# Weight matrices stored by the host as one run per partition and transfer, with a new order of groups at the end of the out stage, at the up entry and in the down stage

## The diff under test

The host stores each weight matrix so that a transfer's data for one partition lies in one run: w_ada, w_out and w_down by blocks of 512 columns, w_kv, w_qo and w_up with their two strips of 256 columns side by side, w_cv with its three strips of 128. A unit is then loaded in two transfers along k, of whole rows, also where there were two strips with one transfer each or three strips with one each. In the out stage the last twelve groups run in another order on TensorE (PESEQ: the third column block of tiles 6 to 8 of the list first), while the adds go by OUTSEQ; the first w_up unit is loaded after the add of (5, 3), and the next two after (8, 0) and (8, 3). The early part of the first three groups takes 13 of 16 k-tiles. ScalarE's order is written out, the second norm of a tile one step later. The first up unit begins with the first block for both j, of which only the first four entries of the list of tiles are waited for, and goes by blocks. In the down stage the first column block is taken in parts of 5 and 4 tiles instead of 7 and 2, and the last begins with a part of 3 tiles instead of 2. The products and the bytes read are the same.

```diff
 OUTSEQ = [(0, 0), (0, 3), (1, 0), (0, 1), (1, 3), (1, 1), (0, 2), (1, 2)] + [(_i, _nb) for _i in range(2, 7) for _nb in range(4)]
-OUTSEQ += [(7, 2), (7, 0), (8, 2), (7, 1), (7, 3), (8, 0), (8, 1), (8, 3)]
+OUTSEQ = OUTSEQ[:24] + [(6, 2), (6, 0), (6, 1), (6, 3), (7, 2), (7, 0), (7, 1), (7, 3), (8, 2), (8, 0), (8, 1), (8, 3)]
+PESEQ = OUTSEQ[:24] + [(6, 2), (7, 2), (8, 2)] + [_g for _g in OUTSEQ[24:] if _g[1] != 2]
+PEBANK = {_g: _n % 6 if _n < 27 else [3, 4, 5, 0][(_n - 27) % 4] for _n, _g in enumerate(PESEQ)}
 TAIL = len(OUTSEQ)
 MISC2_AT = 13
-MEAN_AT, PASS1_AT, PASS2_AT, NORM2_AT, LN2T_AT = {}, {}, {}, {}, {}
-for _i, _t in enumerate([(7, 8, 9, 10, 13), (8, 10, 11, 13, 16), (12, 14, 15, 16, 18), (16, 17, 18, 19, 22), (20, 21, 22, 23, 26),
-                         (24, 25, 26, 27, 30), (28, 29, 30, 31, 33), (33, 34, 34, 35, TAIL), (TAIL, TAIL, TAIL, TAIL, TAIL)]):
-    for _d, _s in zip((MEAN_AT, PASS1_AT, PASS2_AT, NORM2_AT, LN2T_AT), _t):
+MEAN_AT, PASS1_AT, PASS2_AT, LN2T_AT = {}, {}, {}, {}
+for _i, _t in enumerate([(7, 8, 9, 13), (8, 10, 11, 16), (12, 14, 15, 18), (16, 17, 18, 22), (20, 21, 22, 26),
+                         (24, 25, 26, 32), (28, 29, 30, 35), (32, 33, 34, TAIL), (TAIL, TAIL, TAIL, TAIL)]):
+    for _d, _s in zip((MEAN_AT, PASS1_AT, PASS2_AT, LN2T_AT), _t):
         _d.setdefault(_s, []).append(_i)
 EARLY_AT = {len(FILL) + _n: _n for _n in range(3)}
+EARLY_K, LATE_K = [0, 1, 2, 3, 4, 5, 6, 8, 9, 10, 11, 12, 13], [7, 14, 15]
 DK = [[(0, 16), (16, 10), (26, 9), (35, 9)]] + [[(11 * _g, 11) for _g in range(4)]] * 3
-DPARTS = [(TILES[:7], TILES[7:]), (TILES[:5], TILES[5:]), (TILES[:5], TILES[5:]), (TILES[:2],) + tuple([_t] for _t in TILES[2:])]
+DPARTS = [(TILES[:5], TILES[5:]), (TILES[:5], TILES[5:]), (TILES[:5], TILES[5:]), (TILES[:3],) + tuple([_t] for _t in TILES[3:])]
...
-    w_ada = din("w_ada", [D, 6 * D]); bada_d = din("badaT", [128, 96])
-    w_in = din("w_in", [D, INCOLS]); bgate_d = din("bgate", [128, 8])
+    w_ada = din("w_ada", [24, 128, KC, 512]); bada_d = din("badaT", [128, 96])
+    w_kv = din("w_kv", [4, 128, KC, 512]); w_qo = din("w_qo", [4, 128, KC, 512])
+    w_cv = din("w_cv", [8, 128, KC, 384]); w_gate = din("w_gate", [128, KC, 8])
+    bgate_d = din("bgate", [128, 8])
     wconvT_d = din("wconvT", [128, 24]); wmhT_d = din("wmhT", [128, 8])
-    w_out = din("w_out", [D, D]); w_up = din("w_up", [D, 2 * DFF]); wfcT_d = din("wfcT", [128, JF * 3])
-    w_down = din("w_down", [DFF, D])
+    w_out = din("w_out", [4, 128, KC, 512]); w_up = din("w_up", [JF // 2, 128, KC, 512]); wfcT_d = din("wfcT", [128, JF * 3])
+    w_down = din("w_down", [4, 128, JF, 512])
...
-    def unit_pieces(u):
-
-        if u[0] == "ada":
-            return [(0, w_ada_r[:, :, u[1] * 512:(u[1] + 1) * 512])]
+    def unit_source(u):
         if u[0] == "adh":
-            return [(0, w_ada_r[:, 8 * u[2]:8 * u[2] + 8, u[1] * 512:(u[1] + 1) * 512])]
-        if u[0] == "kv":
-            return [(256 * i, w_in_r[:, :, c + u[1] * 256:c + (u[1] + 1) * 256]) for i, c in enumerate((4096, 5120))]
-        if u[0] == "qo":
-            return [(256 * i, w_in_r[:, :, c + u[1] * 256:c + (u[1] + 1) * 256]) for i, c in enumerate((3072, 6144))]
-        if u[0] == "cv":
-            return [(128 * q, w_in_r[:, :, 1024 * q + u[1] * 128:1024 * q + (u[1] + 1) * 128]) for q in range(3)]
-        if u[0] == "out":
-            return [(0, w_out_r[:, :, u[1] * 512:(u[1] + 1) * 512])]
-        if u[0] == "up":
-            return [(256 * i, w_up_r[:, :, c + u[1] * 256:c + (u[1] + 1) * 256]) for i, c in enumerate((0, DFF))]
-        k0, kn = DK[u[1]][u[2]]
-        return [(0, w_down_r[:, k0:k0 + kn, u[1] * 512:(u[1] + 1) * 512])]
+            return w_ada[u[1]][:, 8 * u[2]:8 * u[2] + 8, :]
+        if u[0] == "dn":
+            k0, kn = DK[u[1]][u[2]]
+            return w_down[u[1]][:, k0:k0 + kn, :]
+        return {"ada": w_ada, "kv": w_kv, "qo": w_qo, "cv": w_cv, "out": w_out, "up": w_up}[u[0]][u[1]]
...
-        out_count = [0]
-
         def out_group(t, nb, ks):
-            bank = PS.marks[("o", t, nb)][0] if ks[0] > 0 else out_count[0] % 6
+            bank = PEBANK[(TILES.index(t), nb)]
             u = ("out", nb)
             rows = rows_of(t)
             if ks[0] == 0:
-                out_count[0] += 1
                 if t == 8:
                     wait_unit(u)
                 bank_for(("o", t, nb), bank)
...
                     for b in range(3):
-                        drained(("cv", 7, 0, b))
+                        drained(("cv", 6, 0, b))
                     for c in range(10):
                         drained(("hT", 2, c))
                 i, nb = OUTSEQ[EARLY_AT[s]]
-                out_group(TILES[i], nb, range(14))
+                out_group(TILES[i], nb, EARLY_K)
             if s in KT_AT:
                 key_transposes(*KT_AT[s])
                 spread(*KT_AT[s])
         e.wait_ge(dv.h, dv.at(("gexp", 0)))
         drained(("adaT", 19))
         g_rows(0)
+        for b in range(3):
+            drained(("cv", 7, 0, b))
         for c in range(10):
             drained(("hT", 3, c))
-        for n, (i, nb) in enumerate(OUTSEQ):
-            out_group(TILES[i], nb, range(14, KC) if n < len(EARLY_AT) else range(KC))
+        for n, (i, nb) in enumerate(PESEQ):
+            out_group(TILES[i], nb, LATE_K if n < len(EARLY_AT) else range(KC))
             for j in LN2T_AT.get(n, []):
                 ln2_transposes(j)
 
...
             wait_unit(u)
             if u[1] == 0:
-                for i in range(7):
+                for i in range(4):
                     ln2_done(i)
-                for b in (0, 1):
-                    up_group("ua", 0, b, b)
-                for b in (0, 1):
-                    up_group("ug", 0, b, 2 + b)
+                up_group("ua", 0, 0, 1)
+                up_group("ug", 0, 0, 4)
+                up_group("ua", 1, 0, 2)
+                up_group("ug", 1, 0, 5)
+                for i in range(4, 7):
+                    ln2_done(i)
+                up_group("ug", 0, 1, 0)
                 ln2_transposes(7)
-                for b in (0, 1):
-                    up_group("ua", 1, b, 4 + b)
-                for b in (0, 1):
-                    up_group("ug", 1, b, b)
+                up_group("ug", 1, 1, 3)
+                up_group("ua", 0, 1, 1)
+                up_group("ua", 1, 1, 2)
                 ln2_transposes(8)
                 ln2_done(7)
                 ln2_done(8)
                 for j in (0, 1):
-                    up_group("ua", j, 2, 4 + 2 * j)
-                    up_group("ug", j, 2, 5 + 2 * j)
-                up_count[0] = 4
+                    up_group("ua", j, 2, 1 + j)
+                    up_group("ug", j, 2, 6 + j)
+                up_count[0] = 8
             else:
                 for j in (2 * u[1], 2 * u[1] + 1):
                     for kind in ("ua", "ug"):
...
-        for i in (7, 8):
-            bank = done(("xT", "ln2", i, 1))
+        for i, half in ((7, 0), (7, 1), (8, 1)):
+            bank = done(("xT", "ln2", i, half))
             c0 = col_of(TILES[i])
             for kk in range(8):
-                x = e.tensor_scalar(out=uT[:, 8 + kk, c0:c0 + 128], in0=PSb[bank][:, kk, 0:128], scalar1=modT[:, 3, 8 + kk, 0:1], scalar2=modT[:, 2, 8 + kk, 0:1], op0=ALU.mult, op1=ALU.add)
+                k = 8 * half + kk
+                x = e.tensor_scalar(out=uT[:, k, c0:c0 + 128], in0=PSb[bank][:, kk, 0:128], scalar1=modT[:, 3, k, 0:1], scalar2=modT[:, 2, k, 0:1], op0=ALU.mult, op1=ALU.add)
                 if kk == 7:
                     x.then_inc(PS.drained[bank], 1)
 
...
-        for k in range(TAIL):
-            for i in LN2T_AT.get(k - 1, []):
-                if i > 0:
-                    columns("ln2", i, col_of(TILES[i]), 2, 3, (0, 1))
-            for i in MEAN_AT.get(k, []):
-                out_deviation(i)
-            for i in NORM2_AT.get(k, []):
-                second_norm(i)
+        out_deviation(0)
+        out_deviation(1)
+        second_norm(0)
+        out_deviation(2)
+        second_norm(1)
+        columns("ln2", 1, col_of(TILES[1]), 2, 3, (0, 1))
+        out_deviation(3)
+        second_norm(2)
+        columns("ln2", 2, col_of(TILES[2]), 2, 3, (0, 1))
+        second_norm(3)
+        out_deviation(4)
+        columns("ln2", 3, col_of(TILES[3]), 2, 3, (0, 1))
+        second_norm(4)
+        out_deviation(5)
+        columns("ln2", 4, col_of(TILES[4]), 2, 3, (0, 1))
+        second_norm(5)
+        out_deviation(6)
+        second_norm(6)
+        out_deviation(7)
+        columns("ln2", 5, col_of(TILES[5]), 2, 3, (0, 1))
+        columns("ln2", 6, col_of(TILES[6]), 2, 3, (0, 1))
         out_deviation(8)
+        second_norm(7)
 
...
+        e.wait_ge(x1_out[0].h, x1_out[0].at(6))
+        up_rows(0, 0)
+        e.wait_ge(x1_out[1].h, x1_out[1].at(7))
+        e.wait_ge(ac.h, ac.at(("xn1", 7)))
+        up_rows(1, 0)
         second_norm(8)
-        e.wait_ge(x1_out[0].h, x1_out[0].at(6))
```

(42 more changed lines are left out.)

## The program it belongs to

```python
mod = jax.nn.silu(c.astype(jnp.float32)) @ w_ada + b_ada
sh1, sc1, g1, sh2, sc2, g2 = [t[:, None, :] for t in jnp.split(mod, 6, axis=-1)]
u = _layernorm(x) * (1.0 + sc1) + sh1
p = u @ w_in
...
mix = jnp.concatenate([y_conv, y_mlstm], axis=-1) @ w_out
x = _layernorm(ALPHA * x + (1.0 + g1) * mix) * ln1_g + ln1_b
u2 = _layernorm(x) * (1.0 + sc2) + sh2
up = u2 @ w_up
a, g = jnp.split(up, 2, axis=-1)
ac, ffn_new = _causal_dwconv(a, ffn_buf, w_ffn_conv)
y = (jax.nn.silu(ac) * g) @ w_down
x = _layernorm(ALPHA * x + (1.0 + g2) * y) * ln2_g + ln2_b
```

## The kernel as it stood

| what | value |
|---|---|
| median of 3 runs | 2182.63 us (2176.99 to 2184.04) |
| the profiled execution's own time, span | 2177.44 us, 2175.8 us |
| spans of the 8 cores | 2144.0 to 2175.8 us |
| PE busy | 1934.6 us (89%) |
| PE busy, granted clock in 0 to 50, 50 to 100, 100 to 150 us | 5.60, 19.93, 24.51 us; 1.00, 0.59, 0.67 |
| PE busy, granted clock in 150 to 250, 250 to 350 us | 60.60, 90.45 us; 0.70, 0.91 |
| PE busy in 900 to 1100, 1100 to 1200 us | 173.90, 82.65 us |
| PE busy in 1200 to 1700 us | 499.4 us |
| PE busy in 1760 to 1950, 2050 to 2176 us | 180.5, 107.6 us |
| GpSimd's DMA queue | 256720 packets, 157.33 MB (as written, in bf16), 56.9% of 16 engines' span |
| SyncE's and ScalarE's DMA queue | 54464 packets, 107.76 MB, 16.2% |
| PE waited for DMA into W of w_ada | 21.3 us in 2 waits |

### Its profile

The page is one execution under the profiler, slowest core; times in us unless marked ns, Lnnn a source line. Parts: engine busy times, 40 slices in busy tenths (PEclk is TensorE's granted clock), DMA queues, the critical chain, the costliest instruction groups (busy, mean ns, idle before and its releaser), DMA issues.

```text
span 2175.8 us, 34203 instructions; the slowest of 8 cores (2144.0 to 2175.8 us)
## 1 busy us (share of the span) xinstructions
PE 1934.6 (89%) x11790; PEld 1066.5 (49%) x11790; DVE 869.3 (40%) x1805; ACT 526.6 (24%) x1183; POOL 254.8 (12%) x381
## 2 busy tenths in 40 slices
PE   1345989999999999989778999999999999899987
PEld 1213444445555555544345666666666664344433
DVE  3402541002555555557654333343433430311257
ACT  2201421223444444522752111111211110000000
POOL 1100011010101010103231011101011010100000
PEclk9566989999999999999899999999999999999999
DMA  9996799685958696893396567789345555669675
GB/s 193 185 147 128 164 121 134 103 112 70 152 103 149 104 176 116 142 198 116 136 162 93 69 84 100 98 108 117 40 58 65 72 78 94 117 135 165 118 183 204
DMA packets 311352, 267.28 MB, mean 123 GB/s; under 512 B 59720, under 2 KB 296072, under 8 KB 305160
## 3 DMA queue, kind: packets, MB, share of 16 engines
q0 software_dynamic: 256720, 157.33, 56.9%
q1 hardware_dynamic: 54464, 107.76, 16.2%
HBM read 379.07 MB, written 43.31 MB: 194 GB/s over the span
## 4 chain that ended last, share of the span: by engine, by line
PE 72%; DMA 11%; DVE 8%; issue 4%; ACT 3%; another core or an unknown queue 1%; DVEq 1%; POOL 0%; SPq 0%; ACTq 0%; POOLq 0%
PE ps L973 29%; PE ps L1035 15%; PE ps L669 9%; PE ps L725 9%; PE ps L708 3%; DMA XT<-xp 2%; DMA R<-w_ada 2%; DMA D<-w_down 2%; DMA C0f<-C 1%; DMA R2b<-w_ada 1%; DMA R<-w_up 1%; DVE stt L1064 1%; PE ps L583 1%; PE ps L748 1%
## 5 line engine op out<-in xcount | busy, mean ns | idle before, releaser
L1035 PE MATMUL ps<-D,zT 128*128 128x512 bf16 (+1 forms) x1584 | 349.5, 382 | 15.5 <-DMA D<-w_down 13.9
L725 PE MATMUL ps<-uT,R 128*128 128x364 bf16 x1920 | 317.7, 318 | 0.0
L973 PE MATMUL ps<-uT,WB 128*128 128x364 bf16 x1728 | 267.9, 316 | 0.0
L973 PE MATMUL ps<-uT,WC 128*128 128x364 bf16 x1728 | 267.9, 316 | 0.0
L1035 PEld LDWEIGHTS ps<-D,zT 128*128 128x128 bf16 (+1 forms) x1584 | 155.7, 100 | 209.1 <-issue 33.2
L725 PEld LDWEIGHTS ps<-uT,R 128*128 128x128 bf16 x1920 | 179.0, 97 | 107.3 <-issue 9.9
L973 PEld LDWEIGHTS ps<-uT,WB 128*128 128x128 bf16 x1728 | 166.7, 97 | 100.6 <-issue 1.7
L973 PEld LDWEIGHTS ps<-uT,WC 128*128 128x128 bf16 x1728 | 167.1, 97 | 98.9
L669 PE MATMUL ps<-R,uT 128*128 128x512 bf16 (+1 forms) x576 | 132.8, 387 | 0.0
L669 PE MATMUL ps<-R,uTp 128*128 128x512 bf16 x512 | 121.3, 393 | 9.4 <-DMA R<-w_in 9.4
L1624 DVE TENSOR_SCALAR abuf<-abuf,small 128x4 f32<-128x4 f32 x44 | 10.1, 228 | 292.8 <-ACT abuf L2003 292.8
(11 more groups left out here) (338 smaller groups left out, 2251.4 us busy)
## 6 DMA issues: line engine op xcount, KB each, us to landing
WB<-w_up POOLq DMA_DIRECT2D x18, 1024.0 KB, 13.5
WC<-w_up POOLq DMA_DIRECT2D x18, 1024.0 KB, 13.9
R<-w_ada POOLq DMA_DIRECT2D x16, 1024.0 KB, 28.9
XT<-xp SPq DMA_DIRECT2D x16, 1024.0 KB, 11.9
R<-w_in POOLq DMA_DIRECT2D x16, 1024.0 KB, 22.2
C0f<-C SPq DMA_DIRECT2D x64, 256.0 KB, 6.2
o_sC<-C0f SPq DMA_DIRECT2D x64, 256.0 KB, 6.8
R2a<-w_ada POOLq DMA_DIRECT2D x12, 1024.0 KB, 9.7
```

Of the source, the lines that this page charges most:

```text
L725: m = e.matmul(PSt[bank][:, 0:bn], lhsT=WT[SLOT[u]][:, k, c0:c0 + 128], rhs=uT[:, k, b0:b0 + bn], start=(k == 0), stop=(k == KC - 1))
L973: m = e.matmul(PSt[bank][:, 0:bn], lhsT=WT[SLOT[u]][:, k, c0:c0 + 128], rhs=uT[:, k, b0:b0 + bn], start=(k == 0), stop=(k == KC - 1))
L1035: m = e.matmul(PSt[bank][0:rows, :], lhsT=zT[:, k0 + k, col_of(t):col_of(t) + rows], rhs=WT[SLOT[u]][:, k, :], start=(g == 0 and k == 0), ...
```

## On the chip

The edit saved 1.0% of the run time.

The changed kernel took 2164.32 us (median of 4 runs) beside 2182.39 us for the kernel before on the same chip. The ratio is 0.9897, with a 95% interval of 0.9857 to 0.9937: about 1.0% faster; the medians lie 18 us apart. One run of the changed kernel, 2393.09 us, was disturbed, the cores of one die running longer at a lower granted clock; such runs are in the median but in no ratio here. The changed kernel's other three runs took 2159.84, 2161.82 and 2166.82 us. The profiled execution is the one of 2166.82 us; its slowest core is core 5.

The account below looks back on a forecast made before the run. DMA engines were taken to bound up to about 350 us, single waits the entry of up and the down stage. Terms of 25, 8, 10 and 7 us sum to 50, cut to 41 for overlap: 2142 us, from 2112 to 2176.

Parts of the forecast that it names:

- the sum's largest term: Start of the kernel, up to 350 us: cheaper weight packets save 25 us, and 8 us more from 150 to 350 us.
- the two smaller ones: Entry of up, from the new order: 10 us; down stage, from smaller parts and cheaper packets: 7 us.
- The weights' time on the engines falls by about 35 us in the first 150, which gives 25 us, with 8 us more up to 350.: Start: the weights' 134 engine-us fall by a quarter, about 35; 25 us taken, plus 8 us from 150 to 350 us.
- the HBM that eight cores share: Start: x, VectorE's norms and this shared HBM keep part of the 35 us, so 25 us was taken.
- The weights come near the 22 GB/s per engine of x's packets.: Weight loads: long runs bring an engine from 16.2 GB/s at the start, 18.2 at 360 to 480 us, near 22.
- The granted clock follows TensorE's pauses and changes little.: Start: the granted clock of 0.59 to 0.7 follows TensorE's pauses and should change little.
- In between TensorE is full and faster loads buy nothing.: Between about 350 us and the entry of up: TensorE is full, so faster loads gain nothing.
- the way to a slower kernel: Packets eight times as long hold engines the mLSTM states need, and out groups wait: 2195 us; slower had chance 0.07.
- 10 us at the entry of up.: Entry of up: the new order aims at waits of 13.5 us for ScalarE's columns and 9.0 us for w_up; 10 us.
- 7 us in the down stage.: Down stage: of 13.9 us waited for w_down, smaller parts and cheaper packets save 7 us.

## Review

### Why the time fell by 18 us and not by 41

The forecast was 2142 us, from 2112 to 2176; measured were 2164.32 us against 2182.39 us, ratio 0.9897 (0.9857 to 0.9937). The direction and the range held, the likeliest value missed by 22 us. The direction owes nothing to the sum's largest term, 33 us at the start, of which 2.8 us came; the two smaller ones, at the entry of up and in the down stage, carried it.

**The main cause of the outcome.** The new orders and down parts made the last third faster: with them alone, and the weights stored as before, the kernel took 0.9938 (0.9907 to 0.9969) of the time. The new layout by itself was worth nothing, 1.0005 (0.9976 to 1.0033), since its gains and its losses cancel. (The intervals of 0.9938 and of 0.9897 overlap, so whether the layout adds anything to the orders is not shown.) The layout makes each weight byte cheaper, but it turns the weights into packets of 8192 bytes that take 0.80 us each at the start, and the small loads, x tiles and mLSTM states of SyncE's queue wait behind them. With the same kernel and the same order, but each row of 512 columns padded to 576 in HBM, so that packets stay at 1024 bytes, the ratio was 0.9754 (0.9712 to 0.9796). Long runs in place of padded rows cost 37 us of the slowest core's span (2165.3 against 2128.1 us).

**The weights' time on the engines falls by about 35 us in the first 150, which gives 25 us, with 8 us more up to 350.** The first half nearly held: the weights' share of the engines fell from 89.5% to 69.2% of 150 us, which is 134 to 104 us, a fall of 30 us, of which some 7 us are only that fewer bytes had moved by then (16.52 MB, 17.38 before). The second half failed: the stretch up to the first convolution group ended 2.8 us earlier on the median core (505.6 to 502.8 us), not 33. The saved engine time was not on the path. The forecast kept part of the saving back for the HBM that eight cores share; no run shows such a limit. The path had gone over to eight small loads of constants, the last of which landed 43.1 us after its issue and not 11.6 us, and to the first x tile's load behind them, and so the first normed x tile reached TensorE at 66 us. When GpSimd held its weights back until these constants and the first x tile had landed, the last small load took 2.9 us and the first convolution group came at 474.4 us, 28 us earlier, with the long packets left as they are. So the step that failed was to treat the DMA engines as one pool of time: what counted was who stood behind whom.

**The weights come near the 22 GB/s per engine of x's packets.** In the first 100 us an engine read 20.4 GB/s (2 x 8192 bytes in 0.80 us, as the bf16 packet stands for twice its bytes of float32), where the packets of 1024 bytes had 16.6 GB/s. In 360 to 480 us it was 19.1 GB/s against 18.3. The extrapolation from x's packets was somewhat high at the start; later it gave a gain of 4 GB/s where 0.8 came.

**The granted clock follows TensorE's pauses and changes little.** On the slowest core it was 1.00 in 50 to 150 us after the change, where it had been 0.59 and 0.67, though TensorE was busy less (10.43 and 22.47 us, 19.93 and 24.51 before), and 0.80 and not 0.70 in 150 to 250 us. It differs between cores too: before the change four of the eight had 1.00 and four 0.59 or 0.60 in 50 to 100 us, with 19.5 to 20.0 us of work on each. So the clock did not simply follow the pauses; what it follows here stays open.

**"In between TensorE is full and faster loads buy nothing."** It was nearly full between 500 and 950 us (426.7 of 450 us busy on the slowest core before, 409.9 after), but longer packets could cost there. The stretch from the first convolution group to the first out group grew from 451.5 to 461.6 us on the median core, and by 24.4 us on the slowest (450.9 to 475.3). TensorE's waits for the samples' states went from 3.2 to 28.5 us, behind single state loads of 12 to 23 us that were issued beside w_qo, w_cv and w_out; 19.0 of the 28.5 us followed two loads beside w_out. With w_qo and w_out alone back at rows of 2 KB the stretch was 444.2 us and the kernel took 0.9847 of the time before; with the new orders and the old layout it was 443.9 us, so the layout's cost in this stretch was over 17 us, part of it hidden by a gain of 7.6 us from the orders. The forecast had named it as the way to a slower kernel that long packets hold the engines which the states' transfers need, with a chance of 0.07 and no price in the sum. It was right as a mechanism and wrong as a tail risk: the stretch grew on every core.

**10 us at the entry of up.** 9.7 us on the median core (262.4 to 252.7 us from the first out group to up in full swing). The waits for ScalarE's columns fell from 13.5 to 2.9 us and the one ahead of the first up group from 9.0 to 0.6 us; a new wait of 7.0 us for the second norm took some of it back. With the orders alone it was 7.6 us, with the layout alone 4.1 us, so the orders made most of it.

**7 us in the down stage.** 14.0 us between the first and the last down matmul (359.1 to 345.1 us), of which 4.5 us came back behind the last matmul (12.6 to 17.1 us). The whole 13.9 us of waits for w_down went. It takes only one of the two changes: the orders with their parts of 5 and 4 tiles gave 345.1 us on the old layout, the new layout gave 349.6 us on the old parts. The two gains do not add. The longer end came with the new orders (17.9 us with them alone, 12.6 us with the layout alone). In the trace after, the last tiles' stores of y_p and loads of RW, 4.6 to 5.7 us each, stand in the chain, where before TensorE's own last group did. But with the layout alone such stores and loads stand there too, with the short end, so they do not explain it by themselves; its cause stays open, as no run took the parts out alone.

**What stays open.** With padded rows the first convolution group came at 481.4 us, where the orders alone on the old layout had 505.6 us. Both read w_ada in rows of 2 KB; w_kv went from two strips of 1 KB to rows of 2 KB, w_ada's rows lie 2304 bytes apart and not 48 KB, and the small load of the gate weights, ahead of all others on GpSimd's queue, went from 2048 packets of 16 bytes to 128 of 256 (landed after 7.5 us before, 4.4 us here). Which of the three gives the 24 us was not tried. So of the 37 us between long and padded rows, packet length and the place of the rows in HBM are not told apart by padding alone; that the small loads' wait was the start's loss rests on the run that held the weights back. Nor was holding them back tried with short packets: it may be worth something there too. Why two cores lost 18 us in the out stage with the orders alone is only seen as a wait of 8.1 and 8.2 us for w_out followed by a granted clock of 0.82 in 1050 to 1100 us (1.00 on a core without the wait); no run removed that wait.

### What to carry to other kernels

Ahead of making transfers longer, list what shares the DMA engines with them and is waited for at once: each packet of such a small load can pay one packet of the bulk stream, so a load to 128 partitions paid 8 x 0.80 us here. Either keep the bulk rows at 2 KB beside latency-bound loads (0.9754 against 0.9897), or let the small loads and the first tile of activations land before the bulk begins (28 us of the start), and keep long runs for stages where nobody waits. A lower busy share of the DMA engines is not yet a gain: the fastest kernel with an interval here had them at 50.9% for the weights, the changed one at 43.1%.

### What the runs showed of the hardware that was not expected

- A load of 0.5 KB took 37.6 us from issue to landing, 9.9 us before, with nothing changed on its own queue; what changed was the packets of another.
- The gain of long rows in the rate is modest where the engines are loaded: 16.6 to 20.4 GB/s read per engine in the first 100 us, 18.3 to 19.1 GB/s at 360 to 480 us. In the up stage, where w_up went from strips of 1 KB to runs of 16 KB, the weights' share in 1300 to 1700 us fell from 66.9% to 43.6% for about the same bytes (34.01 and 34.27 MB); TensorE was full there in both, and the time of that stage did not change (574.6 and 573.7 us).
- Small loads land as if an engine changed over after each single weight packet of 8192 bytes: the last two, with 8 packets to an engine, landed 6.4 and 6.2 us behind the one ahead of them, one with 4 packets 3.7 us.
- Holding the first bulk load back from 2.2 to 14.4 us, at a start where the engines were the supposed limit, made the start 28 us shorter.
